# Bias rows folded into the spatial product, and convolutions moved beside the projections that feed them, in a two-block transformer kernel

### What does this kernel compute?

```python
def gmlp_mixer(uv, v_norm_g, w_s, b_s):           # 4 heads of 64, chunks of 128 tokens
    uv = jax.nn.gelu(uv)
    u, v = jnp.split(uv, 2, axis=-1)
    v = rmsnorm_2(v, v_norm_g).reshape(Bsz, nc, CHUNK, GMLP_HEADS, GMLP_HEAD_DIM)
    mixed = jnp.einsum('hts,bcshd->bcthd', w_s * causal, v)
    mixed = mixed + b_s.T[None, None, :, :, None]
    return u * mixed.reshape(Bsz, S, GMLP_W)

def ssd_mixer(z, xbc, dt_raw, conv_w, conv_b, ...):
    xbc = jax.nn.silu(causal_depthwise_conv(xbc, conv_w, conv_b))   # 640 channels, 4 taps
    ...
```

### Which lines change?

VectorE now convolves a tile right after it has read it: `convolve(L, k)` begins with the read of unit `4 + k`, so that the second convolution stands ahead of the inversion of the sum of squares, the third ahead of the norm of `v`, and the fourth ahead of the copy of the turned `v`. On TensorE the bias is no longer one matmul of 2 rows x 512 columns ahead of the eight products of a pair of heads; each product is followed by a matmul of 4 rows x 128 columns that adds the bias of its head. The bias is loaded as 4 rows of 128 into a place of its own, and the columns of two constant matrices are ordered by halves instead of alternately.

```diff
+        bs_now = place("bs_now", [4, P], offset=cursor[0])
...
-        bs_now = at_kb("bs_now", 84, [2, 2, P])
...
-                        sp.dma_start(bs_now[:], a["gmlp_b_s_2"][bass.ds(L, 1)].rearrange("l (k h) t -> h (l k) t", h=2))\
+                        sp.dma_start(bs_now[:], a["gmlp_b_s_2"][bass.ds(L, 1)].rearrange("l h t -> (l h) t"))\
                           .then_inc(s.small_landed, 16)
...
                 for k in range(2):
-
-                    pe.matmul(mb[:, k, :], const[0:2, C_BACK:C_BACK + P], bs_now[:, k, None, :].to_broadcast([2, NT, P]),
-                              start=True, stop=False)
                     for c in range(NT):
                         for par in range(2):
                             h = 2 * k + par
                             out = mb[64 * par:64 * par + 64, k, c * P:(c + 1) * P]
-                            last = pe.matmul(out, gv_tok[:, c, h * 64:h * 64 + 64], ws_t[:, h, :], start=False,
-                                             stop=c == NT - 1)
+                            pe.matmul(out, gv_tok[:, c, h * 64:h * 64 + 64], ws_t[:, h, :], start=True, stop=False)
+                            last = pe.matmul(out, const[0:4, C_IDENT + h:C_IDENT + h + 1].to_broadcast([4, 64]),
+                                             bs_now[:], start=False, stop=True)
                 last.then_inc(s.gm_psum, 1)
...
             def convolve(L, k):
 
+                more_in2(L, 4 + k)
                 w = lambda tap: par2[:, Q_CW + 5 * tap + k:Q_CW + 5 * tap + k + 1]
...
             def gmlp(L):
-                for u in range(5):
+                for u in range(4):
                     more_in2(L, u)
-                convolve(L, 0)
-                more_in2(L, 5)
+                for k in range(2):
+                    convolve(L, k)
                 dve.wait_ge(s.gv_ss, at(L, 1, 1))
                 invert(tmp[0][:], B4, 1.0 / (2 * P)).then_inc(s.gv_inv, 1)
                 dve.wait_ge(s.ws_turned, at(L, 1, 1))
                 dve.tensor_tensor(ws_t[:], B7.rearrange("p (h t) -> p h t", h=4),
                                   tri_st[:, None, :].to_broadcast([P, 4, P]), ALU.mult).then_inc(s.ws_copied, 1)
-                more_in2(L, 6)
+                convolve(L, 2)
                 dve.wait_ge(s.gv_rs, at(L, 1, 1))
...
                 last.then_inc(s.gv_normed, 1)
-                convolve(L, 1)
-                more_in2(L, 7)
+                convolve(L, 3)
                 dve.wait_ge(s.gv_turned, at(L, 1, 1))
...
                 last.then_inc(s.gv_copied, 1)
-                convolve(L, 2)
-                convolve(L, 3)
-                more_in2(L, 8)
                 convolve(L, 4).then_inc(s.conv_done, 1)
...
-        pack[64 * half:64 * half + 64, C_SEL + half:C_SEL + 32:2] = 1.0
-        pack[half::32, C_BACK + 64 * half:C_BACK + 64 * half + 64] = 1.0
+        pack[64 * half:64 * half + 64, C_SEL + 16 * half:C_SEL + 16 * half + 16] = 1.0
+        pack[16 * half::32, C_BACK + 64 * half:C_BACK + 64 * half + 64] = 1.0
```

### Where does the old version spend its time?

One profiled execution on the slowest core, in us unless ns is written; L12 is line 12 of the kernel. 1 busy time (PEld: TensorE's weight loads), 2 busy tenths in 40 slices (PEclk: granted clock), 3 DMA queues, 4 the chain that ended last, 5 costly groups with the idle time before them and its releaser, 6 DMA issues.

```text
span 3743.6 us, 44302 instructions
## 1 busy us (share of the span) xinstructions
PE 3598.4 (96%) x15528; PEld 2811.4 (75%) x15528; DVE 1830.1 (49%) x2238; ACT 1007.9 (27%) x1326; POOL 1408.1 (38%) x583
## 2 busy tenths in 40 slices
PE   8999999999998999999999999998899999889997
PEld 7888766788887888876678888764688886468886
DVE  6441236664416542324665423757472546748163
ACT  3222233222222222222422222343221133332121
POOL 4444322344443444432334444421254432124442
PEclk9999999999999999999999999998999999899998
DMA  4333321233322332331223322311133331113331
GB/s 137 100 96 107 85 57 57 75 96 96 99 96 80 101 96 100 97 85 45 64 77 107 95 100 93 92 33 31 51 107 96 96 90 52 34 45 96 96 99 63
DMA packets 475265, 310.74 MB, mean 83 GB/s; under 512 B 17080, under 2 KB 433947, under 8 KB 475131
## 3 DMA queue, kind: packets, MB, share of 16 engines
q1 hardware_dynamic: 473564, 306.75, 27.3%
q10 hardware_dynamic: 1567, 2.18, 0.2%
HBM read 305.22 MB, written 3.67 MB: 83 GB/s over the span
## 4 chain that ended last, share of the span: by engine, by line
issue 64%; POOL 25%; PE 9%; POOLq 1%; DVE 0%; DMA 0%; ACT 0%; DVEq 0%; ACTq 0%
POOL wl L453 25%; PE bank L471 2%; PE bank L475 2%; PE bank L476 2%; PE bank L490 1%; PE bank L494 1%; PE bank L496 1%; POOLq L452 0%; POOLq L450 0%; PE bank L497 0%; DVE y_sb L2055 0%; DMA onehot<-in_onehot_dram 0%; DVE var L1490 0%; DVE var L1469 0%; DVE out_tok L2061 0%
## 5 line engine op out<-in xcount | busy, mean ns | idle before, releaser
L453 POOL TENSOR_TENSOR wl<-raw,wh 128x1024 fp32r<-128x1024 f32 x576 | 1407.3, 2446 | 2282.2 <-ACT wh L1130 2281.4
L1130 ACT ACTIVATE wh<-raw 128x1024 fp32r<-128x1024 f32 x576 | 607.6, 1056 | 1565.0 <-PE bank L490 757.1
L490 PE MATMUL bank<-xh,wh 128*128 128x512 f32 x2528 | 992.1, 392 | 3.5 <-DVE xl L1463 3.5
L494 PE MATMUL bank<-xl,wh 128*128 128x512 f32 x2528 | 987.2, 391 | 0.0
L496 PE MATMUL bank<-xh,wl 128*128 128x512 f32 x2212 | 864.1, 391 | 0.0
L490 PEld LDWEIGHTS bank<-xh,wh 128*128 128x128 f32 x2528 | 476.4, 188 | 118.1 <-issue 17.9
L494 PEld LDWEIGHTS bank<-xl,wh 128*128 128x128 f32 x2528 | 476.6, 189 | 98.4
L496 PEld LDWEIGHTS bank<-xh,wl 128*128 128x128 f32 x2212 | 417.0, 189 | 88.2
L471 PE MATMUL bank<-hh,wh 128*128 128x512 f32 (+1 forms) x1216 | 473.0, 389 | 0.0
L475 PE MATMUL bank<-hl,wh 128*128 128x512 f32 (+1 forms) x1216 | 473.0, 389 | 0.0
L476 PE MATMUL bank<-hh,wl 128*128 128x512 f32 (+1 forms) x1216 | 473.0, 389 | 0.0
(11 more groups left out here) (357 smaller groups left out, 3388.6 us busy)
## 6 DMA issues: line engine op xcount, KB each, us to landing
raw<-in_ffn_wi_dram SPq DMA_DIRECT2D x176, 512.0 KB, 3.6
raw<-in_mlp_w_dram SPq DMA_DIRECT2D x128, 512.0 KB, 3.7
raw<-in_w_in_dram SPq DMA_DIRECT2D x102, 512.0 KB, 3.5
raw<-in_ffn_wo_dram SPq DMA_DIRECT2D x88, 512.0 KB, 3.5
raw<-in_w_out_dram SPq DMA_DIRECT2D x32, 512.0 KB, 4.0
raw<-in_w_ple_gate_dram SPq DMA_DIRECT2D x16, 512.0 KB, 4.1
raw<-in_w_a_dram SPq DMA_DIRECT2D x8, 512.0 KB, 3.3
raw<-in_w_b_dram SPq DMA_DIRECT2D x8, 512.0 KB, 3.3
```

Of the source, the lines that this page charges most:

```text
L453: gp.tensor_tensor(wl[j][:], raw[j % RAW_SLOTS][:], wh[j][:].bitcast(F32), ALU.subtract)\
L490: first = pe.matmul(out[0:width, :], h[:, c:c + width], rh[:, k, :], start=k == 0, stop=False)
L494: pe.matmul(out[0:width, :], h[:, c:c + width], rl[:, k, :], start=False, stop=False)
L1130: act.activation(wh[n % SPLIT_SLOTS][:], raw[n % RAW_SLOTS][:], ACT.Copy).then_inc(s.hi_ready, 1)
```

### How fast was the old version?

| | |
|---|---|
| time, median of 3 | 3745.37 us (3742.43 to 3746.51) |
| the profiled execution's own time | 3745.37 us |
| its span in the trace | 3743.6 us |
| TensorE matmul busy | 3598.4 us, 96% |
| VectorE busy | 1830.1 us, 49% |
| ScalarE busy | 1007.9 us, 27% |
| GpSimd busy | 1408.1 us, 38% |
| VectorE busy from 2420 to 2431 us (first layer) | 10.30 of 11.00 us |
| granted TensorE clock from 2404 to 2441 us | 1.00 |
| granted TensorE clock from 2441 to 2460 us | 0.82 |

### Faster or slower?

Change in run time: +1.2%.

The changed kernel takes 3790.55 us (median; 3790.13 to 3794.84) where the kernel before took 3745.94 us (3742.43 to 3749.71, measured beside it). The ratio is 1.0119, with a 95% interval of 1.0105 to 1.0135: 45 us slower, about 22 us in each of the two layers.

The account below looks back on a forecast made before the run. TensorE, busy in 96% of the span, was taken to bound the kernel. 2 layers x (2.5 us late norm + 0.4 us bias matmuls) = 6 us, less about 1 us of a later wait: +5 us, 3750 us, between 3742 and 3761.

Parts of the forecast that it names:

- TensorE bounds the stretch: Turning of `v`: TensorE, busy in 96% of the span, waits only 0.30 us there, for the norm on VectorE.
- a later norm is paid in full: Ahead of the turning of `v`: all 2.5 us of the norm's later end become a wait of TensorE, without slack.
- the new bias matmuls cost nothing: Bias and products on TensorE: same column count, about 2 x 1.09 us per pair of heads, so 0; 0.2 taken for less overlap.
- The clock: Behind TensorE's wait for the norm: a possible stretch at the lower clock, 3 us a layer on top, giving 3756 us.
- The late norm: VectorE's convolutions ahead of the norm of `v`: it starts 3.8 us later and, its stretch perhaps shrinking, ends 2.5 us later.
- about 1 us would be given back later: Behind the changed part: the earlier end of the convolutions may shorten a later wait, taking about 1 us off the sum.
- the wait that was named: The later wait that the convolutions' earlier end may shorten, by about 1 us in all.

### Why was the prediction wrong?

The forecast was +5 us (3750 us, 3742 to 3761); measured were +45 us.

**That TensorE bounds the stretch and that a later norm is paid in full: right.** It was argued that TensorE had only 0.30 us of waiting ahead of the turning of `v`. In the changed kernel that wait was 6.3 us and 6.7 us in the two layers, and with VectorE's new order alone (6.3 and 7.0 us) the kernel was 18 us slower.

**That the new bias matmuls cost nothing: wrong, and the main cause of the outcome.** The step that failed counted columns: eight products plus eight bias matmuls of 128 columns, about 2 x 1.09 us for a pair of heads, at most 1.3 us more, of which it took 0.2. Measured were 12.8 and 12.2 us more in the two layers, over 6 us for a pair. With the bias matmuls alone changed the kernel took 3776.35 us beside 3745.55 us: +31 us, where the whole change costs 45. Each change between a product of 128 rows and a bias matmul of 4 rows costs a step of 0.36 us at the full clock, where the same matmuls over 128 rows start 0.22 us apart for two of them. Shown by three runs, all with VectorE's order of before: alternating at each matmul, bias and products take 16.03 us in the first layer; alternating at every second one they take 6.24 us and +14 us of the whole time are left; with bias matmuls of 128 rows in the alternating order they take 3.69 us, and the kernel takes 3746.85 us beside 3744.87 us, no difference that the measurement shows. The Trainium skill, page "TensorEngine Tiling", section "Key Properties", says "Mode switching requires drain: Changing tiling mode (not just tile) drains the TensorE", where a mode is the split of the array by rows and columns; if a 4-row matmul falls under another split than a 128-row one, that rule has the array drained at each change. The traces fit it: a step between 128 and 4 rows is 0.36 to 0.37 us long whether the group has one matmul or two. The drain itself shows in no trace.

The trace of before held a hint. Its weight loads around the two bias matmuls (weight load of TensorE, first layer):

```profile
2431.39 0.29 PEld L882 LDWEIGHTS mb<-bs_now,const 2*128 2x128 f32 x2 [0.39 <-issue]
2432.44 0.85 PEld L888 LDWEIGHTS mb<-ws_t,gv_tok 128*64 128x64 f32 x16 [0.76 <-issue]
2433.46 0.29 PEld L882 LDWEIGHTS mb<-bs_now,const 2*128 2x128 f32 x2 [0.17 <-issue]
```

Usually a weight load runs under the matmul ahead of it with no such gap; here, where the rows go from 128 to 2 and back, each first load starts only when its matmul does (at 2431.39, 2432.44 and 2433.46 us), after an idle time put down to "issue". The kernel before has three such changes of rows inside a layer's bias and products, the changed one has 31.

**The clock: of two places, one left out.** The forecast priced a stretch at the lower clock, 3 us a layer, behind the wait only, and kept it out of its 3750 us. It came in both places. Behind the 6.33 us wait the 512-column matmuls started 0.43 us apart instead of 0.23 for a while, and from the turning of `v` to the bias 2.1 us were lost in the first layer and 2.8 us in the second, near the 3 us of the forecast. And with the bias matmuls alone changed, where TensorE waited only 0.3 us for the norm, the alternating matmuls, while TensorE counted as fully busy, went from steps of 0.36 us to steps of 0.62 us, with a granted clock of 0.66 over their 16.03 us: of the two levels, 2.4 GHz first and 1.2 GHz then. Had the 32 steps stayed at 0.36 us, they would have taken 11.5 us (an estimate from the steps); so of the 14.7 us that this layer lost, about 7.4 us are the changes of rows themselves, and about 7.3 us the clock that fell with them, 4.5 us there and 2.8 us in the unit behind. With bias matmuls of 128 rows in the same order the granted clock stayed at 1.00 there. The Trainium skill, page "TensorE: Matmul & The Clock Gate", Part 1, says that activity of the array releases the throttle and that otherwise it runs at half rate. The two rates agree with the traces (0.43 us against 0.23 us for a matmul of 512 columns). The fall after the wait fits the rule as well; the fall among the alternating matmuls came where the records leave no idle time. What sets off such a fall is open: one came without 4-row matmuls too, in the kernel with the new VectorE order and GpSimd's work held back, where the last eight products took 1.76 us instead of 1.09.

**The late norm: direction right, size off by more than twice, because the stretch moved.** The order was said to bring the end of the norm 2.5 us later: 3.8 us for the convolutions ahead of it at 3.0 us each, less what its own stretched time (5.04 us for two operations that take 0.8 us each) would shrink when it moved. It did shrink, to 1.41 us, but the stretch went to other operations: the second convolution's first operation took 2.52 us instead of 0.55, and the third convolution's three took 6.33 us instead of 2.40. With the 4.9 us between the two traces taken off, the inversion started 4.0 us later (forecast 2.0), the read of unit 6 2.6 us later (forecast 0.8) and the norm 9.7 us later (forecast 3.8); it ended 6.0 us later. The stretch falls on what VectorE runs beside GpSimd, as a comparison of their timelines shows. GpSimd, before and after, first layer, one line of each kernel:

```profile
2413.52 5.21 POOL L453 TENSOR_TENSOR wl<-raw,wh 128x1024 fp32r<-128x1024 f32 x2 [4.50 <-ACT wh L1130]
```

```profile
2422.42 5.12 POOL L454 TENSOR_TENSOR wl<-raw,wh 128x1024 fp32r<-128x1024 f32 x2 [8.48 <-ACT wh L1129]
```

Before, it ran from 2413.5 to 2418.7 us, over the norm that started at 2414.24; after, from 2422.4 to 2427.5 us, over the third convolution, which started at 2421.96 and ended ahead of the norm's start at 2428.82. It follows ScalarE's square root, which follows VectorE's inversion, so it moved along with the chain. When GpSimd's work was held back until behind the norm, with VectorE's new order and the bias matmuls of before, the wait was 2.6 and 3.1 us and the whole cost 9 us instead of 18. So about half of the cost of the order comes from GpSimd's work beside the third convolution. The other half is what was left with the norm at 1.41 us: the added convolutions, of which the second was still stretched (4.38 us instead of 2.40), and the lower clock. The Trainium skill, page "SBUF — State Buffer", section "Who interferes with whom", says that a VectorE instruction with two SBUF inputs contends with a GpSimd one that reads SBUF, and calls the pair of ports that the two share an exclusive lock. The traces agree: the convolution's adding steps have two SBUF inputs, and in the changed kernel one of them took 2.91 us where the kernel before had none above 0.75 us. The convolution's first operation, with one tensor as input, was stretched beside GpSimd too (2.52 us; 2.51 us in one place of the kernel before).

**That about 1 us would be given back later: small, as forecast, but little of it by the wait that was named.** The wait for the running sum in the `ssd` part fell from 1.0 to 0.8 us in the first layer. From the end of the unit behind the products to the first matmul that reads `c_sq` the changed kernel took 71.9 us instead of 73.7 in the first layer and 68.7 instead of 68.9 in the second, 2 us less in all in these two traces; what made up the rest is not shown.

In sum, the main cause of the 45 us is the change between 128 and 4 rows at each bias matmul, with the clock that fell there; the late norm is the smaller one. The first layer lost 12.8 us in bias and products, 1.9 us in the unit behind them, and 8.2 us around the wait (6.0 of waiting, the rest clock).

### What carries over to other kernels?

Keep matmuls of few rows together and away from those of 128 rows. Here two bias matmuls of 2 rows a layer, each ahead of eight products, took 4.15 us together with the products, and one of 4 rows behind each product took 16.9 us with them (first layer); filled up to 128 rows (a one-hot column over rows that may hold anything finite) the same order took 3.69 us and left no difference in the kernel's time (ratio 1.0005, 0.9995 to 1.0014). Price a small matmul by whether its number of rows differs from that of its neighbours, not by its columns alone, and read the granted clock of such a stretch too: here half of what it cost was the lower clock, while TensorE counted as busy. Where an operation of VectorE is stretched beside GpSimd, moving it need not remove the stretch: here it went to what then stood there. Compute a new order with the stretch in it, or move GpSimd's work.

### What did the runs show of the hardware that was not expected?

- A step between a 128-row and a 4-row fp32 matmul of 128 columns took 0.36 us at the full clock and 0.62 us at the lower, with one or with two matmuls in the group (of which two lie in different halves of the columns); two such matmuls of 128 rows, in different halves of the columns, took 0.22 us together.
- Two matmuls in a row that add to the same PSUM place cost nothing extra (32 of them in 3.69 us).
- TensorE's clock fell to the lower level in a stretch of alternating matmuls in which its records leave no idle time (granted clock 0.66 over 16.03 us); with 128 rows in all of them it stayed at 1.00 over 3.69 us.
- Two VectorE operations were stretched beside GpSimd's subtraction: a convolution's adding step with two SBUF inputs, 2.91 us instead of 0.75, and its first operation with one, 2.52 us instead of 0.55.
